# Full 128-row tail block in the experts' gather and turned placement, and three constant products ahead of the first placement's wait

## What was changed

The third block of the gather is multiplied with all 128 rows, and that of the turned placement is turned with all 128 rows (and so gives 128 columns, of which 8 are read). The memset that clears the third block of `XTH` covers all 128 rows. Three products of constants are issued ahead of TensorE's wait for the first placement.

```diff
-                        v.memset(XTH[0:LOW + TD, 2, :].bitcast(F32), 0.0).then_inc(tail_cleared, 1)
+                        v.memset(XTH[:, 2, :].bitcast(F32), 0.0).then_inc(tail_cleared, 1)
...
                 pe.wait_ge(place_ready, n + 1)
                 for i in range(3):
-                    m = P if i < 2 else TD
-                    ins = nc.tensor.transpose(bank[:, P * i:P * i + m], PG[0:m, i, :], C("ident", m, m))
+                    ins = nc.tensor.transpose(bank[:, P * i:P * i + P], PG[:, i, :], C("ident"))
                 ins.then_inc(placeT_pe, 1)
...
                 for i in range(3):
                     if first and (i or not part):
                         pe.wait_ge(rows_lo, 2 * part + (i + 1))
-                    m = P if i < 2 else LOW + TD
                     for x in (XTH, XTL)[0:2 if i < 2 else 1]:
-                        ins = mm(mW[:, 3 - part, :], PL[0:m, i, :], x[0:m, i, 512 * part:512 * part + 512],
+                        ins = mm(mW[:, 3 - part, :], PL[:, i, :], x[:, i, 512 * part:512 * part + 512],
                                  i == 0 and x is XTH, i == 2)
                 ins.then_inc(rows_gathered, 1)
...
+            keep_clock(3, mA[:, 1, 0:T])
             pe.wait_ge(placed, 1)
             for part in range(2):
                 gather_rows(0, part, True)
```

## What the kernel has to compute

```python
def _swiglu(x, wg, wu, wd):
    return (jax.nn.silu(x @ wg) * (x @ wu)) @ wd

def _moe(x, router, router_b, wg, wu, wd):
    ...
    logits = (xt @ router).astype(F32) + router_b
    top_v, top_i = lax.top_k(logits, TOP_K)
    top_w = jax.nn.softmax(top_v, axis=-1)
    gate = jnp.sum(jax.nn.one_hot(top_i, N_EXPERTS, dtype=F32) * top_w[..., None], axis=1)
    y = jnp.zeros((B * L, D), F32)
    for e in range(N_EXPERTS):
        y = y + gate[:, e:e + 1] * _swiglu(xt, wg[e], wu[e], wd[e])
    return y.astype(x.dtype).reshape(B, L, D)
```

## The kernel as it stood

| | us |
|---|---|
| median of 3 runs | 1733.62 (1732.75 to 1737.55) |
| the profiled execution, its own time | 1733.33 |
| its span | 1731.6 |
| PE busy (matmuls) | 1679.0 (97%) |
| DVE busy | 1369.3 (79%) |
| ACT busy | 943.3 (54%) |
| share of PE in the chain that ended last | 88% |
| PE idle before the first gather, ended by VectorE's placement | 1.31 |
| ACT waiting for PE's use of `WH`, from 920 to 1720 us (accumulator mA) | 118.3 |

### One profiled run, no edit

One profiled execution on the slowest core, in us unless ns is written; L12 is line 12 of the kernel. 1 busy time (PEld: TensorE's weight loads), 2 busy tenths in 40 slices (PEclk: granted clock), 3 DMA queues, 4 the chain that ended last, 5 costly groups with the idle time before them and its releaser, 6 DMA issues.

```text
span 1731.6 us, 27622 instructions
## 1 busy us (share of the span) xinstructions
PE 1679.0 (97%) x10718; PEld 1426.2 (82%) x10718; DVE 1369.3 (79%) x1687; ACT 943.3 (54%) x1003; POOL 15.2 (1%) x32
## 2 busy tenths in 40 slices
PE   7998999999999999899999999999999999999997
PEld 6977878899998997697867788787877878787886
DVE  4887865575664887776579899898998989899896
ACT  4644423244333562442436677776777777676774
POOL 1000000000001000000000000000000000000000
PEclk9999999999999999999999999999999999999999
DMA  7533323355552443232728999888988989899980
GB/s 270 204 106 115 106 99 122 146 195 174 192 190 94 159 173 121 93 122 70 285 98 325 346 345 354 330 341 330 355 343 333 359 328 353 328 358 345 346 323 25
DMA packets 59591, 402.69 MB, mean 233 GB/s; under 512 B 8705, under 2 KB 9377, under 8 KB 11601
## 3 DMA queue, kind: packets, MB, share of 16 engines
q1 hardware_dynamic: 54432, 393.60, 61.2%
q0 software_dynamic: 1600, 3.97, 0.7%
q10 hardware_dynamic: 3440, 3.41, 0.6%
HBM read 396.47 MB, written 4.49 MB: 232 GB/s over the span
## 4 chain that ended last, share of the span: by engine, by line
PE 88%; DVE 7%; ACT 2%; DMA 1%; issue 1%; POOL 0%; DVEq 0%; ACTq 0%; SPq 0%; POOLq 0%
PE mA L2281 59%; PE mW L2281 26%; PE mA L2191 1%; DMA slots<-in_w_in_dram 1%; DVE slots_rounded L1614 1%; PE mW L2284 0%; PE mW L2169 0%; DVE V L2048 0%; DVE SCR L1778 0%; DVE BIG L1847 0%; DVE SQ L2027 0%; DVE SQ L2030 0%; DVE SCR L1455 0%; DMA small<-in_m_dram 0%; DVE SCR L1843 0%
## 5 line engine op out<-in xcount | busy, mean ns | idle before, releaser
L1206 DVE TENSOR_TENSOR ring_low<-ring,WH 128x2048 fp32r<-128x2048 f32 x216 | 490.4, 2286 | 29.4 <-ACT WH L803 28.5
L803 ACT ACTIVATE WH<-ring 128x2048 fp32r<-128x2048 f32 x212 | 405.5, 1919 | 116.1 <-PE mA L2281 76.0
L2281 PE MATMUL mA<-XH,slots_rounded 128*128 128x264 f32 x1696 | 363.3, 290 | 4.2 <-DVE SCR L1530 2.8
L2281 PEld LDWEIGHTS mA<-XH,slots_rounded 128*128 128x128 f32 x1696 | 278.0, 189 | 12.7 <-issue 5.7
L2281 PE MATMUL mA<-WH,XEH 128*128 128x512 f32 x704 | 280.3, 398 | 3.6 <-issue 2.6
L2281 PE MATMUL mA<-WH,XEL 128*128 128x512 f32 x704 | 275.3, 391 | 0.0
L2281 PE MATMUL mA<-ring_low,XEH 128*128 128x512 f32 x584 | 230.0, 394 | 0.0
L2281 PE MATMUL mA<-XL,slots_rounded 128*128 128x264 f32 x672 | 193.1, 287 | 0.0
L2281 PEld LDWEIGHTS mA<-WH,XEH 128*128 128x128 f32 x704 | 132.2, 188 | 36.3 <-issue 5.4
L2281 PEld LDWEIGHTS mA<-WH,XEL 128*128 128x128 f32 x704 | 132.2, 188 | 31.7
L1206 DVE TENSOR_TENSOR more_low<-more_ring,WH 128x2048 fp32r<-128x2048 f32 x48 | 109.8, 2288 | 28.6 <-ACT WH L803 28.3
(11 more groups left out here) (462 smaller groups left out, 2918.7 us busy)
## 6 DMA issues: line engine op xcount, KB each, us to landing
ring<-in_moe_dram SPq DMA_DIRECT2D x216, 1024.0 KB, 4.8
slots<-in_w_in_dram SPq DMA_DIRECT2D x58, 1024.0 KB, 4.8
more_ring<-in_moe_dram SPq DMA_DIRECT2D x48, 1024.0 KB, 4.8
slots<-in_ffn_up_dram SPq DMA_DIRECT2D x22, 1024.0 KB, 5.0
slots<-in_ffn_down_dram SPq DMA_DIRECT2D x12, 1024.0 KB, 4.8
slots<-in_w_branch_dram SPq DMA_DIRECT2D x8, 1024.0 KB, 4.8
slots<-in_w_out_dram SPq DMA_DIRECT2D x8, 1024.0 KB, 4.8
con<-in_const_dram SPq DMA_DIRECT2D x1, 1315.0 KB, 13.9
```

What stands on the lines that cost most here:

```text
L803: nact.activation(WH[:, HI_SLOT[j % PAIR], :], expert_slot(j), ACT.Copy).then_inc(weights_hi, 1)
L1206: v.tensor_tensor(expert_low(j), expert_slot(j), WH[:, HI_SLOT[j % PAIR], :].bitcast(F32), ALU.subtract)\
L2281: return nc.tensor.matmul(out, w, x, start=start, stop=stop, skip_group_check=True)
```

## On the chip

The edit saved 0.6% of the run time.

| | before | after |
|---|---|---|
| median, us | 1733.37 (1730.53 to 1737.55, 6 runs) | 1721.99 (1721.37 to 1725.04, 6 runs) |
| ratio | 1 | 0.994, 95% interval 0.9927 to 0.9954 |
| span of the profiled execution, us | 1731.6 | 1720.3 |
| PE busy, us | 1679.0 | 1668.8 |

The kernel is faster by 11.4 us (0.6%; 8.0 to 12.7 us by the interval). The spans differ by 11.3. To see where, each trace is cut at two points that every kernel has: the start of the first gather product, and the start of the first expert's first product (`mA<-WH,XEH`).

What follows compares the result with a forecast made beforehand. TensorE was taken to set the time, busy 797 of 800 us in the loop. Gains of 4.9 (gather products), 1.4 (turned placements) and 1.2 us (first gather) sum to 7.5, giving 1726.3 us, between 1723.5 and 1731.5.

Steps and rivals of the forecast that it cites:

- each low gather product: Loop, third gather block of 40 rows: about 0.38 us lost, 0.35 taken as mean; fourteen give 4.9 us.
- each low turned placement: Loop, turned placement: 0.62 us with three full transposes in place of 0.47 + 0.33; 0.18 each, 1.4 for eight.
- the dip of the granted clock: First gather: about 3.1 us at 1.2 GHz after 1.3 us idle; up to 1.5 us back, 1.2 counted.
- the three constants: Before the first gather: take 0.7 us inside the wait and shorten TensorE's idle time to 0.6 us.
- The feared rival: Loop: VectorE and weight stream can't follow, gain becomes waits, a clock dip follows; about 1740 us; slower given 0.02.

## Looking back

### Why the prediction was right in its mechanism and too high in its time

The main cause of the faster kernel is that TensorE no longer changes between products of full height and products of 40 or 8 rows. In the loop that alone is worth 7.1 us: 824.93 us as the mean of two traces of the kernel before, 817.84 as the mean of two of the changed one, and 817.88 with the high blocks alone, without the constants; the constants alone left it at 824.79.

- **The loop, right within 0.8 us.** The loop runs from the first expert's first product to the end. The prediction priced each low gather product at 0.35 us and each low turned placement at 0.18, 6.3 us together. Measured at one placement: 0.40 us in the first half (1.09 to 0.69 from the last remainder product to the expert's second one), 0.34 in the second (1.47 to 1.13), and 0.23 at the turned placement (0.80 to 0.57). Seven of each half and eight turned placements make 7.0 us, and the loop shows 7.1. The turned placement was mis-sized: the prediction took three full transposes for 0.39 us, a figure for which it shows no row, and the step behind them for 0.23; they take 0.25 and 0.32.
- **Why it costs, shown as far as it goes.** With the low product split in two low ones of half the columns the pair took the same 0.43 us and the loop only 0.2 us more, so it is not a cost of each low product. It is hardly one of each column either, since a low transpose of 8 columns cost 0.23 us and a low product of 512 columns 0.34 to 0.40. That leaves the change of height, down and up. With 104 rows in place of 128 the loop took 818.1 us, so going between 104 and 128 rows costs nothing. The weight load of a low product or transpose waits before it, with nothing that the profile names: up to 0.4 us at the 14 loads of 40 rows and 0.2 us at the 8 of 8 rows, and none at 104. The Trainium skill, page TensorEngine Tiling (Array Packing), Key Properties, says that changing the tiling mode drains TensorE, and its Available Configurations have row modes of 128, 64 and 32. The trace agrees, if a product of 40 or 8 rows runs in a lower row mode and one of 104 does not; no run here shows the mode. That the gap is such a drain, and not another cost of the change, is argued and not shown.
- **The first gather, mis-sized and partly chance.** This is the stretch from the first gather product to the first expert's first product. The prediction took the dip of the granted clock (0.69 over 5 us) as what every execution has, and counted 1.2 us for it and the two low products there. It took the three constants for 0.7 us, too; they last 1.38 and fill the wait. The first trace of each kernel gave a gain of 2.07 (6.69 to 4.62). Of these, 0.6 us are the heights' (5.24 us without a dip before, 4.62 after). The other 1.45 are the dip, and a second trace of the unchanged kernel, with the same 1.31 us of idle time, had none. The constants alone took 1730.86 us beside 1729.84, ratio 1.0001, so their gain is not resolved; the high blocks without them took 1723.73 us, against 1722.72 for the whole change in a later comparison, which does not resolve it either. Of eight traces, three of the four without the constants had a dip in this stretch and none of the four with them, so that the constants keep it away is likely and not shown. The Trainium skill, page TensorE: Matmul & The Clock Gate, Part 1, says that the same kernel shows a different number of slow matmuls from run to run, there at its start. These traces agree in the middle of a kernel, with 6.69 us at a granted clock that fell to 0.50 and 5.24 us at a full one for the same stretch.
- **The step that failed: the zero from which the sum was taken away.** The prediction took its 7.5 us away from the median of three runs, as if every part that the change leaves alone kept its time. It doesn't. (The forecast of 1726.3 is also 0.2 above its own sum: 1733.62 less 7.5 is 1726.1.) Up to the first gather, where the program is the same but for the memset's height and the constants, the two first traces differ by 2.34 us in favour of the changed kernel, and eight traces of six kernels, which differ before it only in these two points, begin that gather anywhere from 896.65 to 900.11 us; the earliest is a kernel without the taller memset. The two traces of the kernel before differ by 2.70 us there, more than it and the changed one do. So nothing here makes this part an effect of the change. Most of it comes from when TensorE's granted clock falls in the mixer of the second layer. In the chain of work that ended last, the products that begin at 711.79 us before and 711.52 after are 0.27 us apart; those that begin at 737.57 and 735.26 are 2.31 apart. From 706 to 710 us the changed kernel already runs at a granted clock of 0.53 and the kernel before at 1.00. The changed kernel's is back at full by 714, while in the first trace of before it is at 0.50 until 716 and at 0.60 on average over the two microseconds behind. Windows of the changed kernel, then of the first trace of before (columns: length; busy us of PE, PEld, DVE, ACT, POOL; PEclk; DMA share; GB/s):

```profile
712.00:714.00 2.00, 2.00 (x5) 0.73 (x4) 0.62 (x2) 1.97 (x3) 0.00 (x0) 0.74 0.03 8
714.00:716.00 2.00, 2.00 (x17) 1.92 (x16) 1.47 (x4) 0.50 (x1) 0.00 (x0) 1.00 0.00 0
```
```profile
712.00:714.00 2.00, 2.00 (x3) 0.96 (x4) 0.89 (x2) 1.97 (x3) 0.00 (x0) 0.50 0.03 8
714.00:716.00 2.00, 2.00 (x5) 0.97 (x4) 1.20 (x4) 0.75 (x2) 0.00 (x0) 0.50 0.00 0
```

The sum of 7.5 us and the 11.3 us by which the two spans differ are 3.8 apart: 2.34 is this chance, 0.87 the first gather (2.07 for 1.2) and 0.59 the loop (6.89 for 6.3). Taken over both traces of each kernel, 7.1 us in the loop and 0.6 in the first stretch are the change's own, 7.7 us, and up to 1.45 comes on top where the constants keep a dip away. A second comparison, with 11 and 22 runs, put the changed kernel at 1722.72 beside 1732.59 us, ratio 0.9955 (0.9943 to 0.9967), that is 5.7 to 9.9 us less; the 7.7 to 9.2 lie inside it, and the first comparison's 8.0 to 12.7 us overlap them. Over all timed runs of the two kernels here, the 60 of the kernel before have a median of 1732.4 us and lie from 1728.5 to 1737.6, the 17 of the changed one have 1722.6 and lie from 1720.7 to 1726.1. The three runs that the forecast started from lay 1.2 us above that first median. The range's lower bound of 1723.5 left no room for such chance, though those three already lay 4.8 us apart.

The feared rival, that VectorE (91% busy in the loop) and the weight stream could not follow, did not come: TensorE is busy for 792 of 795 us of the loop afterwards, and the loop is shorter by all that the low products and transposes had lost (7.1 us against 7.0 added up).

### What to carry to other kernels

In a stream that TensorE bounds, look for single products or transposes with few rows among full ones: zero the rest of the block once and give them the height of their neighbours. Here this was worth 0.34 to 0.40 us a product and 0.23 us a turned block, 7.7 us in all, though it did more work on paper. Before adding up terms, find out from several executions how far the parts that a change leaves alone move by themselves; here it was 3.5 us up to the first gather, nearly half of the gain, and the runs of the unchanged kernel spread over 9.0 us, more than all of it.

### What was not expected of the hardware

- A product of 104 rows among products of 128 costs nothing (steps of 0.23 us on both sides), one of 40 rows costs 0.34 to 0.40 us more than a full one, and split in two of 256 columns it costs no more (0.43 us for the two as for the one). One transpose of 8 rows and 8 columns costs 0.23 us more than one of 128 by 128.
- Three full 128 by 128 transposes ahead of a product take 0.25 us from start to start (976.90 to 977.15), less than two full ones and one of 8 rows did (0.47, 981.37 to 981.84).
- The same 1.31 us of idle time before the same products was followed by a granted clock of 0.50 in three traces, at once in two and after 1.8 us in one, and by a full clock in the fourth.
